# First expert's columns from gathered rows, and the second expert's down rows loaded in parts, in a one-core transformer step

### Which function is being tuned?

```python
aff = softmax(xt @ w_router)                    # 384 tokens, 16 experts
gate, idx = lax.top_k(aff.T, cap)
xe = jnp.take(xt, idx, axis=0)                  # xt = ln(x) * (1 + sc2) + sh2
hid = silu(einsum('ecd,edf->ecf', xe, w_gate)) * einsum('ecd,edf->ecf', xe, w_up)
ye = einsum('ecf,efd->ecd', hid, w_down) * gate[..., None]
out = zeros_like(xt).at[idx.reshape(-1)].add(ye.reshape(-1, D))   # D = 1024, FF = 2816
```

### What does the change do?

The first expert now goes the way of the others. `gather` makes its rows in bank 3 (6 products of 512 columns), ScalarE copies them, and four 128x128 transposes turn them into bank 4, all before the first gate quarter; the insertion in that quarter is gone. VectorE's two modulation steps now both read bank 4 and the first no longer waits on anything but that turn. For the second expert alone, down pairs 0 and 1 are asked for after three gate quarters, pairs 2 to 4 after the fourth, and pairs 5 and 6 after the first up quarter; so groups 0 and 1 come in two loads each.

```diff
--- before.py
+++ after.py
@@ -709,7 +709,17 @@
                 for q in range(2):
                     sp.wait_ge(gate_used, e * 4 + 1 + q)
                     sp.dma_start(quarter(q), gate_up(1, e, 2 + q)).then_inc(land_u[2 + q], 16)
+                if first:
+                    sp.wait_ge(gate_used, e * 4 + 3)
+                    down_rows(e, 0, 2, land_d[0])
+                    sp.wait_ge(gate_used, e * 4 + 4)
+                    down_rows(e, 2, 3, land_d[0])
+                    down_rows(e, 3, 5, land_d[1])
+                    sp.wait_ge(up_used, e * 4 + 1)
+                    down_rows(e, 5, 7, land_d[1])
                 for g, (used, n) in enumerate(((gate_used, 4), (up_used, 1), (up_used, 2), (up_used, 2))):
+                    if first and g < 2:
+                        continue
                     sp.wait_ge(used, e * 4 + n)
                     i0, i1 = DOWN_GROUPS[g]
                     cuts = sorted(i for h, i in LAST_APART if last and h == g) + [i1]
@@ -1215,7 +1225,7 @@
 
             def turn_expert(n):
 
-                pe.wait_ge(xe_cp, n - 1)
+                pe.wait_ge(xe_cp, n)
                 for i in range(4):
                     x = pe.transpose(banks[:, 4, i * P:(i + 1) * P], xe_cols[:, i, :], ident)
                 x.then_inc(xet_done, 1)
@@ -1223,29 +1233,13 @@
             turn_probs(2)
             pe.wait_ge(rt_part, 1)
             pe.matmul(banks[:, 1, 0:CAP_L], one_expert(0), slots[:, 0:CAP_L], start=True, stop=True).then_inc(rt_first, 1)
-            def first_gather(ks, ts):
-
-                for k in ks:
-                    m = 2 * (k % 4) + k // 4
-                    out = banks[:, 3 + m // 4, m % 4 * SLOT:(m % 4 + 1) * SLOT]
-                    for t in ts:
-                        s0 = LAT0 if t else CTX0
-                        x = pe.matmul(out[:, s0:s0 + CAP_L], h2[:, t, :].rearrange("p (n k) -> p k n", k=KT)[:, k, :], sel[:, t, :],
-                                      start=(t < 2), stop=(t != 1))
-                return x
-
             pe.wait_ge(sel_ready, 2)
-            first_gather((2, 3, 6, 7), (1, 2))
+            gather((1,))
             pe.wait_ge(rt_part, 2)
             pe.matmul(banks[:, 1, CAP_L:SLOT], one_expert(0), slots[:, CAP_L:SLOT], start=True, stop=True).then_inc(rt_first, 1)
-            first_gather((4, 5), (1, 2))
             pe.wait_ge(sel_ready, 3)
-            first_gather((2, 3, 6, 7), (0,)).then_inc(xet_done, 1)
-            first_gather((0, 1), (1, 2))
-
-            def rest_gathered():
-
-                first_gather((4, 5, 0, 1), (0,)).then_inc(xet_done, 1)
+            gather((0, 2)).then_inc(xe_done, 1)
+            turn_expert(1)
 
             def turn_slots():
 
@@ -1304,8 +1298,6 @@
                         x = block_products(0, q, kk, b, 2 if first else 0)
                         if first and kk == 0 and (b == 2 or (q == 1 and b == 0)):
                             x.then_inc(first_used, 1)
-                    if first and q == 1 and kk == 0:
-                        rest_gathered()
                 x.then_inc(gate_used, 1)
 
             def up_quarter(e, q, first=False):
@@ -1404,7 +1396,7 @@
                     pe.wait_ge(end_cp, 2)
                 wd = reg(DOWN0, FF // P * D).rearrange("p (i w d) -> p i w d", w=2, d=D)
                 for g, (i0, i1) in enumerate(DOWN_GROUPS):
-                    pe.wait_ge(land_d[g], e * 16 + (48, 48, 32, 16)[g])
+                    pe.wait_ge(land_d[g], e * 16 + ((48, 48, 32, 16) if first else (64, 64, 32, 16))[g])
                     for i in range(i0, i1):
                         if last and (g, i) in LAST_APART:
                             k = LAST_APART.index((g, i))
@@ -1711,6 +1703,8 @@
                 act.wait_ge(xe_done, n)
                 cp(xe, banks[:, 3, :]).then_inc(xe_cp, 1)
 
+            rows_copied(1)
+
             def expert(e, first=False, spread=False, last=False):
                 if spread:
                     for i, row in enumerate((l2g, l2b)):
@@ -1723,13 +1717,13 @@
                         act.wait_ge(gate_used, e * 4 + 4)
                     act.activation(hid[:, i0 * P:i1 * P], banks[:, b, 0:(i1 - i0) * P], ACT.Silu).then_inc(silu_done, 1)
                 if not last and not first:
-                    rows_copied(e + 1)
+                    rows_copied(e + 2)
                 for b, (i0, i1) in enumerate(FCH):
                     act.wait_ge(hidt_done, e * 3 + b + 1)
                     act.activation(hidT[:, i0:i1, :], banks[:, LAST_TURN[b] if last else b, 0:(i1 - i0) * P].rearrange("p (i n) -> p i n", n=P),
                                    ACT.Copy).then_inc(hidt_cp, 1)
                 if first:
-                    rows_copied(e + 1)
+                    rows_copied(e + 2)
 
             expert(0, first=True)
             with act.Fori(1, NE - 2) as e:
@@ -2183,18 +2177,18 @@
             dve.wait_ge(rt_part, 2)
             dve.tensor_copy(slots[:, SLOT:2 * SLOT], slots[:, 0:SLOT]).then_inc(rt_slots, 1)
             dve.tensor_copy(gates[:, SLOT:2 * SLOT], gates[:, 0:SLOT]).then_inc(rt_slots, 1)
-            def modulated(n, turned, m0, m1):
+            def modulated(n, m0=0, m1=KT):
 
                 full = (P, m1 - m0, 2, CAP_L)
                 v, sc, sh = xeT_g[:, m0:m1], sc2x_m[:, m0:m1, :, None], sh2x_m[:, m0:m1, :, None]
-                dve.wait_ge(xet_done, n)
-                dve.tensor_tensor(v, turned.rearrange("p (m g s) -> p m g s", m=m1 - m0, g=2), sc.to_broadcast(full),
+                dve.wait_ge(xet_done, n if m0 else n - 1)
+                dve.tensor_tensor(v, banks[:, 4, :].rearrange("p (m g s) -> p m g s", m=KT, g=2)[:, m0:m1], sc.to_broadcast(full),
                                   ALU.mult).then_inc(xet_scaled, 1)
                 dve.wait_ge(xet_scaled, n)
                 dve.tensor_tensor(v, v, sh.to_broadcast(full), ALU.add).then_inc(xet_cp, 1)
 
-            modulated(1, banks[:, 4, 0:BANK // 2], KT // 2, KT)
-            modulated(2, banks[:, 3, 0:BANK // 2], 0, KT // 2)
+            modulated(1, KT // 2, KT)
+            modulated(2, 0, KT // 2)
             dve.wait_ge(rt_slots, 1)
             dve.wait_ge(rt_log, T)
             dve.tensor_tensor(slot_diag, slots[:, None, 0:SLOT].to_broadcast((NE, NE, SLOT)),
@@ -2246,7 +2240,7 @@
                                         banks[:, 6 + w, :].rearrange("p (e s) -> p e s", s=SLOT)).then_inc(rt_bc, 1)
                     next_selection()
                 if not last:
-                    modulated(e + 3, banks[:, 4, :], 0, KT)
+                    modulated(e + 3)
                 for dc in range(2):
                     dve.wait_ge(down_used, e * FT + (FT + dc if last else FT))
                     cs = slice(dc * BANK, (dc + 1) * BANK)
```

### Where does the old version spend its time?

One profiled execution on the slowest core, in us unless ns is written; L12 is line 12 of the kernel. 1 busy time (PEld: TensorE's weight loads), 2 busy tenths in 40 slices (PEclk: granted clock), 3 DMA queues, 4 the chain that ended last, 5 costly groups with the idle time before them and its releaser, 6 DMA issues.

```text
span 1821.1 us, 19170 instructions
## 1 busy us (share of the span) xinstructions
PE 1668.2 (92%) x7900; PEld 792.5 (44%) x7900; DVE 510.3 (28%) x982; ACT 298.2 (16%) x635; POOL 47.8 (3%) x72
## 2 busy tenths in 40 slices
PE   6999999999999999888898888889888998889897
PEld 3767777778884333332232232323222233223232
DVE  4575647775670201111010111101011111101103
ACT  2453354563330000000000000000000000000001
POOL 2010000011000000000000000000000000000001
PEclk9999999999979999999999999999999999999999
DMA  9873232226587999999999999999999999999996
GB/s 346 285 281 105 71 128 92 93 93 215 221 362 317 425 395 432 427 434 429 431 429 431 429 432 431 428 431 431 430 432 429 432 430 430 431 428 431 431 430 269
DMA packets 65023, 638.52 MB, mean 351 GB/s; under 512 B 5653, under 2 KB 5837, under 8 KB 36557
## 3 DMA queue, kind: packets, MB, share of 16 engines
q1 hardware_dynamic: 61648, 629.83, 83.0%
q0 software_dynamic: 3328, 8.04, 1.4%
HBM read 634.14 MB, written 3.70 MB: 350 GB/s over the span
## 4 chain that ended last, share of the span: by engine, by line
DMA 50%; PE 47%; DVE 3%; issue 0%; ACT 0%; SPq 0%; ACTq 0%; DVEq 0%
DMA ring<-in_w_exp_gate 23%; DMA ring<-in_w_exp_up 23%; PE banks L877 17%; PE banks L1296 15%; DMA ring<-in_w_exp_down 4%; PE banks L1415 2%; PE banks L875 2%; PE banks L829 1%; PE banks L1278 1%; PE banks L892 1%; PE banks L1078 1%; PE banks L1233 1%; PE banks L873 1%; PE banks L1035 1%; PE banks L1009 1%; DMA ring<-in_w_mod 1%
## 5 line engine op out<-in xcount | busy, mean ns | idle before, releaser
L1296 PE MATMUL banks<-ring,O 128*64 128x512 f32 x3048 | 657.0, 582 | 81.7 <-DMA ring<-in_w_exp_up 60.5
L1296 PEld LDWEIGHTS banks<-ring,O 128*64 128x64 f32 x3048 | 211.9, 135 | 528.0 <-issue 421.9
L1415 PE MATMUL banks<-ring,O 128*64 128x512 f32 x1400 | 317.7, 609 | 37.7 <-DMA ring<-in_w_exp_down 33.2
L1415 PEld LDWEIGHTS banks<-ring,O 128*64 128x64 f32 x1400 | 98.9, 140 | 245.4 <-issue 183.8
L877 PE MATMUL banks<-slot_parts,X_parts 128*128 128x512 f32 x672 | 184.3, 403 | 0.0
L2240 DVE TENSOR_TENSOR O<-O,banks 128x512 f32<-128x512 f32 (+1 forms) x48 | 30.9, 644 | 515.7 <-PE banks L1296 487.3
L1724 ACT ACTIVATE O<-banks 128x512 f32<-128x512 f32 (+1 forms) x48 | 23.7, 563 | 736.3 <-PE banks L1296 736.3
L877 PEld LDWEIGHTS banks<-slot_parts,X_parts 128*128 128x128 f32 x672 | 121.2, 188 | 39.4 <-issue 11.8
L2220 DVE TENSOR_TENSOR X<-X,banks 128x512 f32<-128x512 f32 x90 | 61.9, 688 | 190.6 <-PE banks L1278 190.6
L1850 DVE TENSOR_TENSOR slot_parts<-ring,slot_parts 128x512 fp32r<-128x512 f32 x168 | 105.7, 688 | 16.6 <-ACT slot_parts L1471 15.9
L2253 DVE TENSOR_TENSOR O<-banks,O 128x512 f32<-128x512 f32 x32 | 20.7, 686 | 319.4 <-PE banks L1415 319.4
(11 more groups left out here) (296 smaller groups left out, 1136.2 us busy)
## 6 DMA issues: line engine op xcount, KB each, us to landing
ring<-in_w_exp_up SPq DMA_DIRECT2D x61, 2816.0 KB, 33.8
ring<-in_w_exp_gate SPq DMA_DIRECT2D x58, 2816.0 KB, 32.1
ring<-in_w_exp_down SPq DMA_DIRECT2D x29, 3072.0 KB, 28.3
ring<-in_w_exp_down SPq DMA_DIRECT2D x14, 4096.0 KB, 31.6
ring<-in_w_in SPq DMA_DIRECT2D x16, 2048.0 KB, 8.8
ring<-in_w_exp_down SPq DMA_DIRECT2D x24, 1024.0 KB, 33.2
ring<-in_w_mod SPq DMA_DIRECT2D x16, 512.0 KB, 11.4
O<-in_w_mod SPq DMA_DIRECT2D x8, 1024.0 KB, 5.2
```

The costliest lines, as they stand in the source:

```text
L1296: x = pe.matmul(banks[64 * w:64 * w + 64, 3 * m + b, 0:(i1 - i0) * P], xeT[:, 2 * (k % 4) + k // 4, :], w4[:, w, i0 * P:i1 * P], start=(k ...
L1415: x = pe.matmul(banks[64 * w:64 * w + 64, (4 if last else 6) + dc, :], hidT[:, i, 64 * w:64 * w + 64], rows[:, w, dc * BANK:(dc + 1) * BAN ...
```

### What were the times without the change?

| What | Number |
|---|---|
| Time, median of 3 (lowest to highest) | 1823.35 us (1822.95 to 1823.68) |
| The profiled execution: time, span | 1822.89 us, 1821.1 us |
| TensorE busy, share of the span | 1668.2 us, 92% |
| Chain that ended last | DMA 50%, TensorE 47%, VectorE 3% |
| DMA share, 540-542 / 542-544 / 544-552 / 552-554 / 554-556 / 556-558 / 558-560 us | 1.00 / 0.36 / 0.00 / 0.46 / 0.66 / 0.89 / 0.20 |
| DMA share, 560-600 / 600-640 us | 1.00 / 1.01 |
| DMA share, 642-644 / 644-646 / 646-648 us | 0.89 / 0.08 / 0.75 |
| DMA share, 670-690 / 800-900 / 1000-1400 / 1400-1780 us | 1.01 / 1.01 / 1.00 / 1.00 |
| Granted clock, 530-554 / 554-556 / 556-690 us | 0.50 / 0.97 / 1.00 |

### What happened to the run time?

The kernel needs nearly the same time, 0.38% less.

The kernel after takes 1816.22 us (median of 6, 1815.59 to 1817.57), beside 1823.51 us for the kernel before (6 runs, 1822.95 to 1823.95). The ratio is 0.9962, 95% interval 0.9949 to 0.9974: 7.3 us faster. The profiled execution has a span of 1814.2 us (1821.1 before).

A forecast was written before the change was run, and what follows sets the result against it. From about 560 us transfers bound the kernel, so the end moves by the idle DMA time closed: 2.8 + 2.0 + 2.8 = 7.6 us, and 1823.4 - 7.6 = 1815.8 us, range 1813.8 to 1818.6.

The forecast's parts named there:

- First step: First hole, 542.7 to about 561.8 us: the new column path starts the first expert's gate quarter some 2.8 us earlier.
- Second step: First expert's gate quarter: 8 small products no longer cut into it, 2.0 us in the sum.
- Third step: Hole near 645 us, second expert's down rows waiting for its fourth gate quarter: it closes, 2.8 us in the sum.
- The feared loss: TensorE's new pauses keep the clock at 0.50 some 20 us longer, giving back 10 us: 1826 us; slower, chance 0.02.

The follow-up runs named there:

- longer pause: Changed kernel with 42 more transposes in the second expert's turn at about 665 us: 1816.36 us, beside 1815.21 us for the changed kernel.
- early pause: Changed kernel with 24 more transposes in the first expert's turn, forecast at about 614 us: 1819.12 us, ratio 0.9975.

### Why was the prediction right?

The kernel was forecast at 1815.8 us and took 1816.2 us; of the 7.6 us forecast, 7.3 us came.

**The main cause is idle transfer time that was closed.** From some 560 us on the 16 DMA engines are the limit: outside the holes the DMA share is 1.00 to 1.01 in all long windows up to 1780 us, with about 430 GB/s from 600 us on, before and after. The end therefore moves by the idle DMA time that is taken out. Two holes were shortened or closed: one up to 562 us, in which nothing can be asked for until the first expert's gate quarter has used its buffers, and one near 645 us, where the second expert's down rows waited for its fourth gate quarter. Each part of the change was measured alone: with only the new column path the kernel took 1818.0 us (5.6 us faster; 5.0 us by the interval between the same two loads in the traces), with only the loads in parts 1821.3 us (2.3 us faster; 2.9 us by that interval). The Trainium skill (DMA: Bandwidth & Descriptors, Where 436 GB/s comes from) puts the ceiling of the ports at 435.2 GB/s; the 430 GB/s of these traces agrees, and there was hardly any rate left to gain, only idle time.

**First step, the earlier gate quarter: right in size, uneven in its parts.** The forecast was that the gate quarter starts 2.8 us earlier; it was 2.74 us (10.35 to 7.61 us from the first product on the selected rows to the quarter). One term was mis-sized: the gather was put at 1.5 us for the first tile and 1.8 us for the other two, 3.3 us in all, and took 1.92 and 1.94 us. Twice the 1.91 us that the second expert's gather takes at the full clock would have given it. The 0.4 us too few for the first tile cost nothing, and that was luck: the indices of the context tokens, which the next product waits for, came only 0.1 us before that tile's end (542.36 to 542.46 us). Turn and modulation were put at 1.2 and 0.9 us and took 1.13 and 0.88 us; twice the second expert's 0.75 us for the turn would have been too much.

**Second step, the cut out of the quarter: right, and finer than a single trace can tell.** The forecast was 2.0 us for the 4 small products (8 records) that no longer interrupt the gate quarter; the stretch from its start to the turn of the slots shrank by 1.98 us (14.14 to 12.16 us). In eight traces that stretch is 13.8 and 14.1 us with the interruption and 11.7 to 12.4 us without, by when the clock rises. Since the loads of the first expert are asked for as each part of the quarter is used, all of it shortens the first hole: its down rows were asked for 4.74 us earlier.

**Third step, the second hole: right in mechanism, a little small in the trace.** The idle time while the second expert's down rows wait for its fourth gate quarter was put at 2.6 us from three windows, and at 2.8 in the sum. By the rates of those windows (383, 34 and 197 GB/s instead of 430) it was (47 + 396 + 233) x 2 / 430 = 3.1 us. Two pairs asked for after the third gate quarter fill it: the windows of 2 us around it (636 to 654 us) have 389 GB/s or more in the changed kernel. Alone the loads in parts gave 2.3 us by medians and 2.9 us in the traces, of which some 0.4 us was an early rise of the clock in that trace.

**The feared loss didn't come.** TensorE's three new pauses (for copy, turn and modulation) could have put off the return to the full clock. In the granted clock it came about 4.1 us after the first gate product before, and 4.4 us after it in the changed kernel, still at 0.50 until then. Over eight traces it came 3.3 and 4.1 us after in the two with the old path and 3.4 to 5.1 us after in the six with the new one. A later rise of some tenths of a microsecond with the new path isn't excluded by that; half of it would be its cost. The Trainium skill (TensorE: Matmul & The Clock Gate, What's actually happening) says that the point of the rise moves by about 0.5 us either way from run to run with where the first matmul lands; these traces agree that it moves, but with a wider spread, 1.8 us in all.

**The chain of waits alone would have misled.** It goes through TensorE from about 598 to 726 us in the changed kernel, but for 1.5 us at 665 us that run over ScalarE, so it seems that each microsecond of TensorE there sets the end. But 4.8 us of useless transposes at 665 us made the kernel 1816.4 us, 1.2 us over the changed kernel measured beside it and within its spread, with the DMA share at 1.00 or more in each window of 10 us from 670 to 730 us: the transfers had a backlog there. 2.9 us of the same transposes at 612 us, where the backlog was thin, gave 1819.1 us, 2.9 us over the changed kernel; the rate sank to 275 GB/s in one window of 2 us, where the changed kernel had 442, and to 403 GB/s from 616 to 666 us, where it had 426. It was right to price the change by DMA windows and not by that chain. The Trainium skill (DMA: Bandwidth & Descriptors, Anatomy of one DMA) says the DMA engines don't wait on semaphores and only consume their queues, the waits being the issuer's; so what counts is whether the queue has run dry when the issuer is released. The longer pause agrees: the next request came 4.7 us later, and the rate stayed at 428 GB/s or more.

Not settled: by medians the column path gave 0.6 us more and the loads in parts 0.6 us less than in the traces, within a spread of 1 to 3 us between runs of one kernel, and with the rise of the clock moving by up to 1.8 us between them. And what the early pause costs, 1.7 us by its trace (2.1 with the rise of the clock set equal) or 2.9 us by the medians, stays open.

### What carries over to other kernels?

Where transfers are saturated to the end, list the windows in which the DMA share drops, and value a change by how much of them it fills; here 4.8 us of extra TensorE work between holes cost 1.2 us by the medians and 0.1 to 0.3 us by the traces, because the transfers had a backlog. A chain of waits that runs through a busy engine doesn't show that backlog: compare the time of the next request with the time at which what was asked for earlier is through. One hole here came where a large load waited for the last user of its whole buffer; splitting it so that its first part waits only for the buffer freed first gave 2.3 us by the medians without any work taken away.

### What did the runs show of the hardware?

Two products of 32 output rows (bank rows 0 and 64) took 1.92 us, and four such products (rows 0, 32, 64, 96, two tiles of tokens) took 1.94 us, both at the clock of 0.50 in the changed kernel: twice the work in the same time. The Trainium skill (TensorEngine Tiling (Array Packing), Key Properties) says that array tiles work independently and in parallel; for fp32 products of 512 columns these rows agree. The whole gather of three tiles by rows costs 3.9 us at the low clock and 1.91 us at the full clock.

The old path's 24 products of 32 columns with full 128x128 blocks (48 records) took 4.0 + 5.9 + 2.1 = 12.0 us. They gained nothing from the clock: 16 records in 4.01 us and 24 in 5.92 us at 0.50, 8 records in 2.09 us at 1.00, about 0.25 us for each at either level, while the gather by rows halves its time.

In the changed kernel the granted clock was at 0.50 before TensorE's pauses of 0.3 to 1 us between 540 and 548 us and stayed there through them; in the kernel before it stayed at 0.50 through 10 us of closely spaced small products. In all eight traces it rose 3.3 to 5.1 us after the first gate product.
